# Norm and constants moved into the mixer's block, and the last stage's first operands loaded into ring places

## What was changed

The stage of constants and `norm_transpose` are gone as blocks. Their work stands at the start of the mixer's block: the identity, then x in eight buffers of its own (space that the mixer uses later for `ra` and `ia`), then the mixer's weight tiles, with the larger constant table after the fourth of them. VectorE scales four tiles and ScalarE four; TensorE transposes six tiles, multiplies for the first half of tile g0, transposes the last two, and goes on. In `experts`, the sync engine, once its last expert weight is issued, loads the gate weight, x of two tiles and the two norm weights into ring places 12 to 17, each when the place's last user is done. The stage that loaded the norm weights is gone; `finish` takes all its buffers from the ring's space, and loads the embedding product of each of the first two tiles after the gathers of that tile have landed, with a semaphore of its own.

```diff
@@ -93,74 +93,6 @@
-def norm_transpose(nc, S, space, x_tile, col, hT, ident, minus_half, tag):
...
@@ -1307,7 +1239,7 @@
-def mixer(nc, S, arena, w_dram, wr_dram, w_out_dram, hT, K2, cols, clear_extra):
+def mixer(nc, S, arena, x_tile, w_dram, wr_dram, w_out_dram, hT, K, K2, cols, params, zero, clear_extra):
@@ -1319,7 +1251,7 @@
-    uses = (halves(*items[:12]) + [("mean", f) for f in range(2)] + halves("l0") + [("var", f) for f in range(2)]
+    uses = ([("g0", 0), ("v0", 0), ("g0", 1), ("v0", 1)] + halves(*items[2:12]) + [("mean", f) for f in range(2)] + halves("l0") + [("var", f) for f in range(2)]
             + gates + halves("l1", "l2", "l3"))
@@ -1348,12 +1280,20 @@
         sd = take(SEQ)
-        ra, ia = take(CT, SEQ), take(CT, SEQ)
+        ria = take(2 * CT, SEQ)
+        ra, ia = ria[:, 0:CT], ria[:, CT:2 * CT]
+        xt, xn, sq = ria, xr, sd
         w_out = arena[:, 0:KT * D]
         sp_ = sb("mx_sp", [P, 6, CT])
+        ss = sb("mx_ss", [P, TT])
+        rstd = sb("mx_rs", [P, TT])
         pp = [ctx.enter_context(nc.psum_tensor(f"mx_p{i}", [P, HALF], F32)) for i in range(4)]
         pc = ctx.enter_context(nc.psum_tensor("mx_pc", [P, 2, SEQ], F32))
+        p_t = pc.rearrange("p a (k n) -> p a k n", n=P)
         s_w = [S(f"mx_w{i}") for i in range(4)]
+        s_x = [S(f"mx_x{t}") for t in range(TT)]
+        (s_kb, s_cols, s_k2, s_zero, x_sq, x_rs, xn_dve, xn_act, x_turned, h_ready) = (
+            S("mx_" + n) for n in ("kb", "co", "k2", "ze", "xq", "xs", "xd", "xa", "xt", "hr"))
         s_wri, s_clear, s_c, s_pc = S("mx_wri"), S("mx_clear"), S("mx_chain"), S("mx_pool")
@@ -1394,12 +1343,19 @@
             def _(sp):
+                sp.dma_start(K[:], params["consts_b"]).then_inc(s_kb, 16)
+                for t in range(TT):
+                    sp.dma_start(xt[:, t], x_tile(t)).then_inc(s_x[t], 16)
+                    if t == 0:
+                        sp.dma_start(cols[:], params["cols2"]).then_inc(s_cols, 16)
                 for i, (name, off) in enumerate(order):
...
                         sp.dma_start(wri[:], wr_dram).then_inc(s_wri, 16)
+                        sp.dma_start(K2[:], params["consts2"]).then_inc(s_k2, 16)
+                sp.wait_ge(s_zero, 1)
                 clear_extra(sp, s_clear)
@@ -1414,6 +1370,11 @@
                 c = Chain(pool, s_pc)
+                pool.wait_ge(s_kb, 16)
+                for t in range(TT):
+                    pool.wait_ge(x_sq, t + 1)
+                    rsqrt_of_mean(nc, c, rstd[:, t:t + 1], ss[:, t:t + 1], D, minus_half).then_inc(x_rs, 1)
+                nc.gpsimd.memset(zero[:], 0.0).then_inc(s_zero, 1)
                 j = POOL_TILE
@@ -1427,11 +1388,30 @@
             def _(pe):
+                def turn(t):
+                    normed(pe, t)
+                    if t >= 2:
+                        pe.wait_ge(h_ready, t - 1)
+                    for k in range(KT):
+                        last = nc.tensor.transpose(p_t[:, t % 2, k, :], xn[:, t % 4, k * P:(k + 1) * P], ident)
+                    last.then_inc(x_turned, 1)
+                pe.wait_ge(s_kb, 16)
                 for b in uses:
                     kind = b[0]
+                    if b == ("g0", 0):
+                        for t in range(0, 6):
+                            turn(t)
+                        pe.wait_ge(h_ready, TT // 2)
+                    elif b == ("v0", 0):
+                        for t in range(6, TT):
+                            turn(t)
+                    elif b == ("g0", 1):
+                        pe.wait_ge(h_ready, TT)
                     if kind == "mean":
...
                         if f == 0:
+                            pe.wait_ge(s_k2, 16)
                             c_ready.all(pe)
@@ -1474,7 +1454,7 @@
                         if tap >= 4:
-                            act.wait_ge(s_pc, tap - 3)
+                            act.wait_ge(s_pc, TT + tap - 3)
                         to = prod[:, tap % 3] if tap else cb[:, j]
@@ -1510,6 +1490,15 @@
+                for t in range(TT):
+                    act.wait_ge(s_x[t], 16)
+                    if t:
+                        act.wait_ge(x_sq, t)
+                    nc.scalar.activation(sq[:], xt[:, t], ACT.Square, accum_out=ss[:, t:t + 1]).then_inc(x_sq, 1)
+                for t in range(BY_DVE, TT):
+                    act.wait_ge(x_rs, t + 1)
+                    act.wait_ge(x_turned, t - 3)
+                    nc.scalar.activation(xn[:, t % 4], xt[:, t], ACT.Copy, scale=rstd[:, t:t + 1]).then_inc(xn_act, 1)
                 evacuate("g0")
@@ -1623,6 +1612,22 @@
                 c.did(nc.vector.memset(xb[:, :, 0:LRU_W - 1], 0.0))
+                def evacuate(t):
+                    dve.wait_ge(x_turned, t + 1)
+                    nc.vector.tensor_tensor(hT[:, :, t * P:(t + 1) * P], p_t[:, t % 2],
+                                            cols[:, C2_MIX:C2_MIX + 8].unsqueeze(2).broadcast_to([P, KT, P]),
+                                            ALU.mult).then_inc(h_ready, 1)
+                dve.wait_ge(s_cols, 16)
+                for t in range(TT):
+                    if t < BY_DVE:
+                        dve.wait_ge(x_rs, t + 1)
+                        dve.wait_ge(s_x[t], 16)
+                        nc.vector.tensor_scalar(xn[:, t], xt[:, t], rstd[:, t:t + 1], None, ALU.mult).then_inc(xn_dve, 1)
+                    if t:
+                        evacuate(t - 1)
+                evacuate(TT - 1)
                 lam = cols[:, C2_LAM:C2_LAM + CT]
@@ -2072,7 +2077,34 @@
-def experts(nc, S, arena, w1, w3, w2, hf_dram, y_slots, R, idx, K, K2, y_of, w_out, routing):
+class Ahead:
+    PLACE, TILES, WEIGHT_AT, ROWS_AT = 2048, 2, 14, 12
+    def __init__(self, S, arena, x_dram, w_gate, rows_dram):
+        at = lambda place, n: arena[:, place * self.PLACE:place * self.PLACE + n]
+        self.wg = at(self.WEIGHT_AT, KT * D).rearrange("p (k n) -> p k n", n=D)
+        rest = at(self.ROWS_AT, 4 * D).rearrange("p (a n) -> p a n", n=D)
+        self.xt, self.ple_gain, self.final_gain = [rest[:, 0], rest[:, 1]], rest[:, 2], rest[:, 3]
+        self.s_w, self.s_x, self.s_rows = [S("fn_w0"), S("fn_w1")], [S(f"fn_x{i}") for i in range(self.TILES)], S("fn_rows")
+        self.x_dram, self.w_gate, self.rows_dram = x_dram, w_gate, rows_dram
+    def load(self, sp, place_free):
+        for h in range(2):
+            for p in range(2):
+                place_free(self.WEIGHT_AT + 2 * h + p)
+            sp.dma_start(self.wg[:, 4 * h:4 * h + 4], self.w_gate[:, 4 * h:4 * h + 4]).then_inc(self.s_w[h], 16)
+        place_free(self.ROWS_AT)
+        for t in range(self.TILES):
+            sp.dma_start(self.xt[t], self.x_dram[t * P:(t + 1) * P, :]).then_inc(self.s_x[t], 16)
+        place_free(self.ROWS_AT + 1)
+        for to, at in ((self.ple_gain, R2_PLE), (self.final_gain, R2_FIN)):
+            sp.dma_start(to, self.rows_dram[:, at:at + D].broadcast_to([P, D])).then_inc(self.s_rows, 16)
+def experts(nc, S, arena, w1, w3, w2, hf_dram, y_slots, R, idx, K, K2, y_of, w_out, ahead, routing):
@@ -2139,6 +2171,15 @@
+                def place_free(i):
+                    m, was, before = loads[i]
+                    if was == 2:
+                        sp.wait_ge(y_part, 2 * last_pass[m] + before + 1)
+                    else:
+                        sp.wait_ge(h_part, 4 * last_pass[m] + 2 * was + before + 1)
+                ahead.load(sp, lambda p: place_free(max(i for i in range(len(loads)) if i % NR == p)))
             @block.gpsimd
@@ -2268,18 +2309,24 @@
-def extra_blocks(nc, S, sems, w1, w3, w2, hf_dram, y_slots, idx, K, over):
+def extra_blocks(nc, S, arena, sems, w1, w3, w2, hf_dram, y_slots, idx, K, over):
...
@@ -2360,28 +2407,37 @@
-def finish(nc, S, x_dram, em_dram, w_gate, y_dram, out_dram, R, rows, K):
+def finish(nc, S, arena, ahead, x_dram, em_dram, y_dram, out_dram, R, K):
...
...
+        wg, xt, em = ahead.wg, ahead.xt + [take(D) for _ in range(NB - 2)], take(NB, D)
+        y = take(NB, 2, D)
+        xn = take(2, D)
+        xT = take(2, KT, P)
+        sg, fo, sq = take(2, D), take(2, D), take(D)
...
-        s_w = [S(f"fn_w{i}") for i in range(4)]
+        s_w = ahead.s_w
...
-        s_x, s_o = [S(f"fn_x{i}") for i in range(NB)], two("o")
+        s_x, s_o = ahead.s_x + [S(f"fn_x{i}") for i in range(2, NB)], two("o")
...
+        s_e = [S(f"fn_e{i}") for i in range(NB)]
@@ -2395,14 +2451,13 @@
                         sp.wait_ge(s_f, t - NB + 1)
-                    sp.dma_start(xt[:, t % NB], x_dram[t * P:(t + 1) * P, :]).then_inc(s_x[t % NB], 16)
-                    sp.dma_start(em[:, t % NB], em_dram[t * P:(t + 1) * P, :]).then_inc(s_x[t % NB], 16)
-                load(0)
-                load(1)
-                for i in range(4):
-                    sp.dma_start(wg[:, 2 * i:2 * i + 2], w_gate[:, 2 * i:2 * i + 2]).then_inc(s_w[i], 16)
-                for t in range(2, TT):
+                    if t >= len(ahead.xt):
```

(96 more changed lines are left out.)

6 lines of the change are left out of this document (1 added, 5 removed).

## The program it belongs to

```python
h = _rmsnorm(x, g_mix[i])
z = h @ w_in[i]                                   # 1024 x 2048
conv_v, conv_g, lru_x, lru_g = jnp.split(z, [...], axis=-1)
y_conv = _conformer_conv(conv_v, conv_g, ...)     # v * sigmoid(g), 31 taps, layer norm, silu
xr = _causal_depthwise_conv(lru_x, ...)           # 4 taps
y_lru = _rglru(xr, ...) * jax.nn.gelu(lru_g)
x = x + jnp.concatenate([y_conv, y_lru], axis=-1) @ w_out[i]
hf = _rmsnorm(x, g_ffn[i]).reshape(B * S, D)
eid, gate = _hier_route(hf, w_group[i], b_group[i], w_expert[i], b_expert[i])
x = x + _routed_experts(hf, eid, gate, w1[i], w3[i], w2[i]).reshape(B, S, D)
e = _rmsnorm(p[i] @ w_ple[i], g_ple_proj[i])
pg = jax.nn.sigmoid(_rmsnorm(x, g_ple[i]) @ w_ple_gate[i])
x = x + pg * e
return _rmsnorm(x, g_final)
```

## Where the time went without the edit

| what | value |
|---|---|
| median of 3 runs | 3074.44 us |
| profiled execution: its time, its span | 3079.3 us, 3077.5 us |
| mean granted TensorE clock | 0.971 |
| PE busy | 2844.6 us (92%) |
| DVE, ACT, POOL busy | 1270.0, 844.2, 256.1 us |
| DMA | 381.50 MB, mean 124 GB/s |

### Profiler output for the unedited kernel

One profiled execution on the slowest core, in us unless ns is written; L12 is line 12 of the kernel. 1 busy time (PEld: TensorE's weight loads), 2 busy tenths in 40 slices (PEclk: granted clock), 3 DMA queues, 4 the chain that ended last, 5 costly groups with the idle time before them and its releaser, 6 DMA issues. The chain is left out here.

```text
span 3077.5 us, 34654 instructions
## 1 busy us (share of the span) xinstructions
PE 2844.6 (92%) x14126; PEld 1563.8 (51%) x14126; DVE 1270.0 (41%) x1817; ACT 844.2 (27%) x1300; POOL 256.1 (8%) x379
## 2 busy tenths in 40 slices
PE   8999999998998999999998995999997999998778
PEld 4676865455544675865455543443453333433233
DVE  2353527567522253627567522897233010100134
ACT  1312214455421312224455421326002010100022
POOL 0000000001110000000001110530003000000020
PEclk9999999999998999999999997999998999999989
DMA  3111110101113111110101113122418999999761
GB/s 129 30 28 35 35 28 28 55 1 69 42 48 111 30 28 35 29 35 24 59 1 69 42 48 111 41 107 92 146 62 322 421 374 416 397 395 405 301 260 69
DMA packets 140927, 381.50 MB, mean 124 GB/s; under 512 B 10464, under 2 KB 82144, under 8 KB 115936
## 3 DMA queue, kind: packets, MB, share of 16 engines
q1 hardware_dynamic: 126944, 328.92, 28.6%
q0 software_dynamic: 6912, 25.17, 2.2%
q10 hardware_dynamic: 6912, 25.17, 2.0%
HBM read 328.90 MB, written 50.33 MB: 123 GB/s over the span
## 5 line engine op out<-in xcount | busy, mean ns | idle before, releaser
L2182 PE MATMUL ex_p<-arena,ex_xT 128*32 128x512 f32 (+2 forms) x1696 | 337.5, 595 | 15.4 <-DMA arena<-in_w 8.9
L2182 PEld LDWEIGHTS ex_p<-arena,ex_xT 128*32 128x32 f32 (+2 forms) x1696 | 120.8, 132 | 215.2 <-issue 208.4
L1463 PE MATMUL mx_p<-hT,arena 128*128 128x512 f32 x512 | 222.7, 597 | 5.6 <-DMA arena<-in_w_in 5.6
L468 PE MATMUL u_gs_b<-u_hT,u_gs_w 128*128 128x512 f32 x512 | 225.1, 596 | 0.0
L468 PE MATMUL v_gs_b<-v_hT,v_gs_w 128*128 128x512 f32 x512 | 225.1, 596 | 0.0
L2259 DVE TENSOR_TENSOR ex_h<-ex_p,ex_s 128x512 f32<-128x512 f32 x24 | 26.9, 1119 | 362.7 <-ACT ex_s L2237 362.7
L2205 PE MATMUL ex_py<-arena,ex_hT 128*32 128x512 f32 (+2 forms) x848 | 169.4, 594 | 0.8 <-ACT ex_hT L2243 0.8
L1463 PEld LDWEIGHTS mx_p<-hT,arena 128*128 128x128 f32 x512 | 98.1, 192 | 129.4 <-issue 123.4
L468 PEld LDWEIGHTS u_gs_b<-u_hT,u_gs_w 128*128 128x128 f32 x512 | 95.7, 190 | 115.4 <-issue 112.5
L468 PEld LDWEIGHTS v_gs_b<-v_hT,v_gs_w 128*128 128x128 f32 x512 | 95.7, 190 | 115.4 <-issue 112.5
L1843 PE MATMUL ex_py<-arena 128*128 128x512 f32 x256 | 113.6, 602 | 4.7 <-PEq L2586 3.3
(11 more groups left out here) (509 smaller groups left out, 4489.7 us busy)
## 6 DMA issues: line engine op xcount, KB each, us to landing
arena<-in_w SPq DMA_DIRECT2D x192, 1024.0 KB, 19.6
u_gs_w<-in_w_in SPq DMA_DIRECT2D x24, 512.0 KB, 4.0
v_gs_w<-in_w_in SPq DMA_DIRECT2D x24, 512.0 KB, 4.0
slot_results<-ex_y ACTq DMA_DIRECT2D x24, 512.0 KB, 8.1
arena<-x_layers SPq DMA_DIRECT2D x16, 512.0 KB, 4.1
arena<-in_w_in SPq DMA_DIRECT2D x16, 512.0 KB, 3.9
slot_results<-zero_row SPq DMA_DIRECT2D x1, 8192.0 KB, 25.3
u_lf_x<-in_x SPq DMA_DIRECT2D x8, 512.0 KB, 8.9
```

What stands on the lines that cost most here:

```text
L468: last = nc.tensor.matmul(out[0:w, :], wt[:, n % SCAN_RING, k, 0:w], half(hT[:, k], f), start=(k == 0), stop=(k == KT - 1))
L1463: last = nc.tensor.matmul(bank(b)[:], wt[:, i % 4, k, :], half(hT[:, k], f), start=(k == 0), stop=(k == KT - 1))
L2182: last = nc.tensor.matmul(ps[c:c + width, :], xT[:, b % 2, k, c:c + width], w13(n, j, k), start=(k == 0), stop=(k == KT - 1))
```

## Forecast, written ahead of the run

TensorE is busy 92% of the span, and its gaps ahead of the mixer and the last stage are on the path, so time removed there comes off the end: 3074.4 - 17 - 17 = 3040 us, range 3032 to 3050.

## Measured

The edit saved 1.0% of the run time.

The changed kernel takes 3045.39 us (median of 4 runs, 3042.83 to 3047.37) beside 3074.14 us before (3073.29 to 3074.47): a ratio of 0.9899, 95% interval 0.9885 to 0.9913, or 26.7 to 35.4 us less. The medians differ by 28.8 us; the ratio makes it 31.0 us, and its interval holds both. On a second chip it was 3044.87 us beside 3075.53 us, 0.9901 (0.9885 to 0.9918). The forecast was 3040 us (3032 to 3050), 34 us less.

A forecast was written before the change was run, and what follows sets the result against it.

The forecast's parts named there:

- the head: Chain of loads and small steps ahead of the mixer, from the constants' issue to the first projection: gain about 17 us.
- the tail: Chain ahead of the last stage's first gate product: product to start near 2932 for 2949.05, 17 us sooner.
- the first projection 20 us earlier: Mixer's start: x issued sooner, eight squares ending near 1869, g0's first half near 1873 for 1893.2, its weight already there.
- 2 to 4 us for two tiles of transposes: Mixer's start: two tiles' transposes still to be done between products, subtracted from the 20 us.
- a gather started 8.7 us sooner: Last stage's start: without the stage of norm weights, first gather issued at 2914.7 for 2923.37.
- a landing in 6 to 10 us for 11.7: Last stage's first gather: lands in 6 to 10 us, with x, e and weights that shared its queues loaded ahead.
- 3 us of wait for the gate weight: Last stage, first add to first product: of 14.0 us, some 11 are add, norm, transpose and copy, the rest weight wait.

## Review

### Why the prediction was nearly right, and where it was not

The main cause of the gain is time in which TensorE stood waiting at two stage boundaries, and most of it is the first: from the issue of the mixer's first constant to its first projection there were 39.3 us, and there are now 19.7. The merged block alone, put into the kernel before, had 20.9 us there and took 3061.9 us beside 3077.19 us of the kernel before. The second boundary, from the last expert result to the end, went from 168.6 to 155.9 us; with that half alone (early loads, no stage of norm weights) it was 154.8 us and the kernel took 3061.72 us. Together the two stretches fell by 32.3 us. The medians of the whole kernel fell by 28.8 us, the ratio makes it 31.0, and its interval is 26.7 to 35.4.

The forecast was 34 us: 17 for the head and 17 for the tail. The head gave more and the tail less, and that the sum came so near is in part that these two misses have opposite signs.

**The head was forecast at 17 us and gave 19.6.** The forecast put the first projection 20 us earlier; it came 19.6 earlier, counted from the first constant. What was taken off, 2 to 4 us for two tiles of transposes that are now done between products, was the term that was mis-sized. The transposes took 1.9 us, and they were made good: before, the first projections ran slow, with a longest matmul of 1222 ns and a granted clock of 0.60 from 1890 to 1900, the ten microseconds in which they start. After the change no projection matmul lasted over 595 ns and the clock was 0.90 from 1870 to 1880. From the first projection to the last one's start there were 258.8 us before and 258.2 after. Before, the first product came after 5.62 us of idle time; after, right behind two tiles of transposes. The Trainium skill's page "TensorE: Matmul & The Clock Gate", Part 1, says that an array that has been idle runs its first matmuls at 1.2 GHz. The trace of the kernel before agrees: its products start at 1893.21, and the clock was 0.50 (1.2 GHz) until 1897 and 1.00 from 1898.

This gift does not come in every execution. In a kernel with the same merged block, changed only in the last stage, the first 16 projection matmuls took 8.31 us, not 7.03, with the clock at 0.50 at their start, though TensorE had transposed for 3.7 us just ahead of them; the pause ahead of those transposes was 2.0 us and not 1.2.

**Where the head's gain comes from.** With x loads again issued only as squares finish, in the otherwise changed kernel, the first projection came 8.0 us later and the kernel took 3052.03 us. So at least 8.0 us are the eight buffers, which put all of x, and the weights behind it, into the queue at once. (The two buffers of before waited for a tile's scaled copy too, and the eighth square started 21.7 us after the first, where that kernel had 18.4 and the changed one 11.7.) The other 11.6 us are what the rest of the merge, with what is left of the pacing, gave: x is issued 0.4 us after the first constant, not 4.0; the weights arrive while tiles are normed, where TensorE had waited 5.6 us for them; the first product starts before the last two tiles are transposed. No run took these apart from each other or from the split of the scaling between VectorE and ScalarE.

**The tail was forecast at 17 us and gave 12.7. Two of its terms failed.** The terms were a gather started 8.7 us sooner, a landing in 6 to 10 us for 11.7, and 3 us of wait for the gate weight. They give 17 us only with the landing at its short end of 6; with 8 they give about 15.

- The first gather was to start 8.7 us sooner. Between the last expert result's copy and that gather there were 14.5 us, and 8.3 after: 6.2 us. The last of the loads that were moved early landed near 2892 us, 2 us after the last result's store was issued at 2889.64, and the store took 5.2 us to land instead of 2.6. With those loads moved back into the last stage it took 2.6 us again, and the gather started 5.7 us after the copy: 8.8 us sooner than before, as the forecast had it without the slower store. In two more kernels with the early loads, where those loads landed in 10.1 us and not 11.7, the store took 3.1 and 3.2 us and the gather started 6.2 and 6.3 us after the copy. So what early loads cost here varies from one execution to the next, 0.5 to 2.6 us of the gather's start. The Trainium skill's page "DMA: Bandwidth & Descriptors", section on queues, rings and completion order, says that the DMA engines take turns between the queues that have work, a packet at a time; the slower store, 5.2 us for 2.6 while those loads were under way, agrees with that.
- 3 us were booked as a wait for the gate weight, which read 14.0 us from first add to first product as 11 of work and 3 of weight. That was wrong. It is 14.0 us in every kernel that keeps TensorE's order, the changed one with its weight long landed and the one with these loads moved back into the last stage too. In the kernel before, the first quarter of the weight, all that the product's start needs, was issued at 2924.47 and landed 14.8 us later, near 2939.3, almost 10 us ahead of the product at 2949.05. The product stands behind the transposes of the second tile, and those wait for that tile's norm (4.09 us of idle time, released by VectorE). With these transposes moved into the product, the first product started 10.8 us after the add. So the step fails as a reading: what the forecast took for the weight was the order of TensorE's instructions, and 11 us of work was right.

The gather itself took 7.0 us to land, within the forecast's 6 to 10. Products and end gave 1.8 us that were not in the sum (128.4 to 126.6 us): TensorE no longer waits 0.97 us for the third tile, and the first product took 14.97 us, not 15.69.

**Where traces and times differ.** The profiled executions differ by 33.2 us, the medians by 28.8. The profiled execution before was 4.9 us above its own median, and the long stretch from first projection to last expert result, which the change was not meant to shorten, varied from 1013.4 to 1018.0 us over eight profiles of eight executions. A part of that is the granted clock: the same 16 matmuls of the mixer took 8.80 us in two executions and 7.1 in the others. Which stretch was long in the profile of before isn't known.

Loading ahead and removing a stage are worth about the same in the tail: with the loads in the last stage but the stage of norm weights still gone, the last expert result's copy to the end was 161.8 us, between 168.6 (166.9 in a second profile of that tail) and 155.9.

### What to carry to other kernels

At a stage boundary, count from the first thing that the new stage issues to TensorE's first real product, and look at what each load waits for: here two buffers paced the loads by the work on the tiles before, and pacing by the squares alone put the first projection 8.0 us later. Loads moved early aren't free for whatever must land at the boundary itself: here the last store took up to 5.2 us for 2.6. Issuing them so early that they have landed when the last store goes is what this suggests; no run tried it. A wait ahead of a product should be tried on the instruction order (what stands before it on its engine, and for whom) before it is booked to a large load that happens to arrive at the same time.

### What the runs showed of the hardware that was not expected

Here a product that started sooner after an idle time gained little, as the clock rose no sooner. With the second tile's transposes moved into it, the first gate product started 3.2 us earlier after the first add; its matmuls took 16.55 us for 14.77 and 14.41, and with the transposes inside it less than 0.8 us of the 3.2 was left at the end. The transposes of one tile ahead of it, 1.97 us of work at 0.50 of the clock, did not raise it.

At the head the transposes did raise it. In the changed kernel the clock stood at 0.50 from 1860 to 1870 and went to 1.00 at 1872, after four tiles of transposes with pauses of under 2 us, so the first projection began at the full level, which paid for the two tiles of transposes between the products. It took no such row of tiles in the kernel with the x loads paced: after 8.94 us of idle time, two tiles of transposes (3.27 us, begun at 0.50) stood just ahead of the first projection, and its 16 matmuls took 7.03 us, as at the full level. And it isn't sure: in a third execution, with the same head as the changed kernel, the clock rose earlier, near 1866, was back at 0.50 at 1870 after TensorE had paused for 2.0 us, and the first projection began at 0.50 and took 8.31 us.
